# A stream of 512 KB units fetched as two transfers of 64 partitions each

**Trace summary.** The page is one execution under the profiler, slowest core; times in us unless marked ns, Lnnn a source line. Parts: engine busy times, 40 slices in busy tenths (PEclk is TensorE's granted clock), DMA queues, the critical chain, the costliest instruction groups (busy, mean ns, idle before and its releaser), DMA issues.

```text
span 771.6 us, 10353 instructions; the slowest of 8 cores (756.9 to 771.6 us)
## 1 busy us (share of the span) xinstructions
PE 704.0 (91%) x4258; PEld 430.7 (56%) x4258; DVE 233.5 (30%) x440; ACT 161.9 (21%) x304; POOL 57.7 (7%) x42
## 2 busy tenths in 40 slices
PE   4469999999999999979998999899999999999763
PEld 1146666655665665649773555566667777753110
DVE  0253243423654621184223003101401301035313
ACT  0324210231111121152223212221121111112010
POOL 0153300000000000051103001100000000000000
PEclk9758999999999999997899999999999999999997
DMA  8998987678999999998799999999999999999993
GB/s 257 326 302 272 298 245 195 171 218 239 249 257 270 253 284 269 277 282 260 233 325 320 336 318 319 332 332 320 329 323 325 321 297 313 286 279 308 332 338 119
DMA packets 60141, 218.54 MB, mean 283 GB/s; under 512 B 6848, under 2 KB 7104, under 8 KB 59840
## 3 DMA queue, kind: packets, MB, share of 16 engines
q1 hardware_dynamic: 60096, 217.89, 92.4%
HBM read 217.34 MB, written 0.52 MB: 282 GB/s over the span
## 4 chain that ended last, share of the span: by engine, by line
PE 78%; DMA 12%; DVE 6%; SPq 1%; ACT 1%; issue 1%; DVEq 0%; ACTq 0%
PE ps L845 28%; DMA raw<-stream 10%; PE ps L869 8%; PE ps L895 5%; PE ps L934 5%; PE ps L896 4%; PE ps L897 4%; PE ps L935 4%; PE ps L936 4%; PE ps L862 4%; PE ps L965 3%; PE ps L978 3%; DMA x_rows<-own_rows 3%; PE ps L957 1%; DVE xl L1119 1%; SPq L569 1%
## 5 line engine op out<-in xcount | busy, mean ns | idle before, releaser
L845 PE MATMUL ps<-raw,own 128*64 128x512 f32 x804 | 214.9, 633 | 22.8 <-DMA raw<-stream 22.8
L1173 DVE TENSOR_REDUCE zt<-ps 128x256 f32<-128x512 f32 x46 | 31.8, 691 | 227.5 <-PE ps L978 206.3
L845 PEld LDWEIGHTS ps<-raw,own 128*64 128x64 f32 x804 | 46.1, 139 | 82.5 <-issue 49.6
L869 PEld LDWEIGHTS ps<-q,raw 128*128 128x128 f32 x512 | 62.9, 200 | 31.2 <-issue 31.1
L934 PE MATMUL ps<-pt_hi,xh 128*128 128x256 f32 x256 | 75.6, 295 | 0.0
L869 PE MATMUL ps<-q,raw 128*128 128x64 f32 x512 | 66.9, 286 | 7.4 <-DVE q L1179 7.4
L935 PE MATMUL ps<-pt_lo,xh 128*128 128x256 f32 x256 | 72.3, 283 | 0.0
L936 PE MATMUL ps<-pt_hi,xl 128*128 128x256 f32 x256 | 72.3, 282 | 0.0
L706 ACT ACTIVATE tr<-ps,nw 128x256 fp32r<-128x256 f32 x80 | 34.4, 471 | 175.4 <-PE ps L869 141.1
L895 PE MATMUL ps<-xh,tr 128*128 128x512 f32 (+1 forms) x160 | 65.6, 410 | 0.0
L1235 DVE SCALAR_TENSOR_TENSOR tr<-ps,nw,tr 128x256 fp32r<-128x256 f32 x80 | 35.7, 480 | 97.1 <-ACT tr L706 96.8
(11 more groups left out here) (181 smaller groups left out, 701.9 us busy)
## 6 DMA issues: line engine op xcount, KB each, us to landing
raw<-stream SPq DMA_DIRECT2D x374, 512.0 KB, 8.3
raw_more<-stream SPq DMA_DIRECT2D x34, 512.0 KB, 10.6
x_rows<-own_rows SPq DMA_DIRECT2D x1, 1024.0 KB, 20.7
ik_raw<-ikw SPq DMA_DIRECT2D x1, 640.0 KB, 22.1
x_t<-own_t SPq DMA_DIRECT2D x1, 512.0 KB, 3.2
x_again<-own_rows SPq DMA_DIRECT2D x1, 512.0 KB, 14.8
post_b<-post_w SPq DMA_DIRECT2D x1, 512.0 KB, 16.9
out<-o_rows SPq DMA_DIRECT2D x4, 128.0 KB, 2.3
```

The lines of the kernel that those rows point to most:

```text
L845: ins = mm(ps[T * kk:T * kk + T, p % 2, :], rows[:, first + 2 * k + kk, :], w[:, GC * kk:GC * kk + GC], start=k == 0, stop=k == units_of(n ...
L869: ins = mm(key_psum(a, c)[:, T * h:T * h + T], w[:, col:col + P], q[:, first + h, :], start=True, stop=True)
```

**Starting point.**

- median of 3 runs: 770.3 us (769.57 to 777.32)
- profiled execution: 773.89 us, span of its slowest core 771.6 us
- span of the 8 cores: 756.9 to 771.6 us
- TensorE busy (matmul): 704.0 us, 91%
- VectorE, ScalarE, GpSimd busy: 30%, 21%, 7%
- moved by DMA: 218.54 MB, mean 283 GB/s
- share of 16 DMA engines, main queue: 92.4%
- chain that ended last: PE 78%, DMA 12%, DVE 6%

**Reference program.**

```python
z = rms_norm(x) @ w_in                     # split into the columns of all branches
y_ret = silu(rg) * group_norm(retention(rq, rk, rv))
y_dsa = silu(ag) * top_k_attention(aq, ak, av, iq, ik, iw)
y_mem = silu(mg) * cross_attention(mq, rms_norm(mem) @ w_mem_kv)
merged = sigmoid(g_ret) * (y_ret @ w_up_ret) + sigmoid(g_dsa) * (y_dsa @ w_up_dsa) \
       + sigmoid(g_mem) * (y_mem @ w_up_mem)
x = x + rms_norm(merged @ w_o)
```

**Change tried.** Each unit is fetched by two transfers, partitions 0 to 63 and 64 to 127 (T is 64, P is 128), each 256 KB in rows of 4 KB. Both add 16 to the slot's semaphore, so the waits for a unit want 32 for each use of the slot.

```diff
-                sp.dma_start(raw_place(u), stream[u]).then_inc(raw_in[slot], 16)
+                for rows in (slice(0, T), slice(T, P)):
+                    sp.dma_start(raw_place(u)[rows], stream[u, rows]).then_inc(raw_in[slot], 16)
...
-                act.wait_ge(raw_in[slot], 16 * (uses + 1))
+                act.wait_ge(raw_in[slot], 32 * (uses + 1))
...
-                pe.wait_ge(raw_in[slot], 16 * (uses + 1))
+                pe.wait_ge(raw_in[slot], 32 * (uses + 1))
```

**After the run.** Slower: a run takes 12.2% more time than it did.

The changed kernel took 885.9 us in the median of 4 runs (866.02 to 909.81), the kernel before 773.8 us beside it. The ratios given with an interval leave out executions in which one die was granted a lower clock than the other, or which took over 1.5% more than the kernel's fastest. So taken the ratio is 1.122, with a 95% interval of 1.107 to 1.137; it rests on 866.02 and 867.47 us of the changed kernel, the second from an execution beside the four. Its 880.24 and 891.48 us came with the same granted clocks, 0.93 to 0.95 on every core, so the spread from 866 to 891 us is the changed kernel's own, and between the medians the loss is 14%. The profiled execution took 891.48 us.

A forecast was written before the change was run, and what follows sets the result against it. The prediction took the kernel to be bound, or nearly, by its one stream of weights: 408 x 2.2 = 898 us plus some 30 us of head, other transfers and tail, 930 us in all, with 8 chances in 10 for 790 to 1090 us.

The forecast's parts named there:

- The kernel is bound by its stream, or close to it where the change acts: From 500 to 600 us DMA share 1.00, 1.6 us a unit; from 80 to 160 us 2.4 us, TensorE filling the time.
- 64 partitions fill slower: Late loads x_again and post_b: the second needed 2.7 us for 512 KB, against 1.6 us for a unit over 128 partitions.
- The rival: post_b's 2.7 us belongs to its repeated source row; a unit stays 1.6 us, time 770 or 765 us; within 1%: 0.12.
- The 16 engines are partly out of step, so a unit costs 2.2 us, between 1.6 and 2.7: In the weight stream, halves overlap in part: 2.2 us a unit, 408 x 2.2 = 898 us.
- the two bounds: Per unit of the stream: 1.6 us if halves overlap perfectly, 2.7 us if every half runs at post_b's rate, 1100 us.
- the 30 us of head, other loads and tail: Outside the weight stream: some 30 us of head, other transfers and tail, added to 898 us.
- Most stretches become bound by the stream: At 2.2 us a unit, most stretches of the kernel are bound by the stream.
- 408 more issues of 0.33 us cost nothing: On SyncE's queue, 135 us of added issues in all; it mostly waits for free buffers, so that alone costs nothing.

**Why the prediction held, and where its numbers were off.**

The cause of the loss, 12% between the fastest runs and 14% between the medians, is which partitions a transfer covers, not that there are twice as many. When each unit came as the even and then the odd partitions, with the same 816 transfers of 64 partitions and 256 KB, the kernel took 789.6 us, against 885.9 us with the lower and the upper 64 and 773.8 us with one transfer a unit. Split by columns instead, 816 transfers over all 128 partitions, it took 787.2 us. A packet, the 4 KB that a DMA engine writes into one partition, took 159 ns in the median before (mean 207), 258 ns with lower and upper halves (mean 255), and 159 ns again with even and odd ones (mean 206). Why a transfer to 64 neighbouring partitions slows the packets, by engines that hold each other up in pairs or otherwise, is inferred from the factor of two and not shown, as no trace says which engine wrote which partition.

- **The kernel is bound by its stream, or close to it where the change acts.** Right in the second half: from 500 to 600 us the slowest core has 253 GB/s instead of 326, and 590 matmuls instead of 770.
- **64 partitions fill slower.** Right, and it was the step that carried the forecast. It rested on one late 512 KB load into 64 partitions that landed 2.7 us behind its neighbour. The packets of the kernel before confirm it: 8 KB packets took 309 ns in the median in a load over 128 partitions and 632 ns in the two late loads over 64. The rival put the 2.7 us on the second load's source, one row of HBM read 64 times. That was wrong: in order of their start the first half of these packets took 625 ns and the last half 634 ns, so the load with distinct rows was as slow; and the halved stream, which repeats no row, had slow packets too.
- **The 16 engines are partly out of step, so a unit costs 2.2 us, between 1.6 and 2.7.** The cost came out between the two bounds as forecast, and its size a little too large. No row gave the 2.2; it was a choice between the bounds, and that it lay so near was in part luck. In the profiled execution the last fetch was issued at 857.4 us and landed some 20 us later: 877 / 408 = 2.15 us a unit on the slowest core, head and other loads included. From 500 to 600 us, at 253 GB/s, a unit took 2.07 us there, and 2.11 to 1.71 us over the eight cores. So the term of 2.2 us was too large by 0.1 us and more, and the 30 us of head, other loads and tail were partly counted within it. Against the median of 885.9 us the sum of 930 us was 5% too high, against the fastest runs, 866 and 867 us, 7%. That the engines run apart is seen in the semaphores: a transfer raises its semaphore in 16 steps, taken as one for each engine, and in the kernel before the first and the last of a unit came 1.9 to 4.3 us apart. That this gives the relief fits one run, but is not shown by itself: with two lower halves and then two upper halves the kernel took 938.9 us, against 883.3 us in the alternating order.
- **Most stretches become bound by the stream.** Only partly right. The DMA engines are full from 80 us on, but until 320 us TensorE works nearly as before, since that part had used a unit only every 1.9 to 2.4 us. At 320 us the slowest core of the changed kernel had issued 1448 matmuls, that of the kernel before 1470. Nearly all of the added time comes behind that point.
- **408 more issues of 0.33 us cost nothing.** Nearly so; the price was too low. An issue for 64 partitions took at least 0.47 us, where the least for 128 was 0.33. The median was 0.58 us against 0.33, but not for the shape alone: with units cut by columns, 816 transfers over 128 partitions, it was 0.51. Two issues, 1.2 us, are still less than the 2.1 us of a unit. With even and odd partitions an issue took 0.60 us in the median, and that run lost at most 2.5%; the run cut by columns lost 2.0% (1.1 to 2.9%), which the number of transfers or the shorter rows may have cost.

The Trainium skill, SBUF — State Buffer, section "Door 1: The DMA port swizzle", says that partitions 0 to 63 reach only 8 of 16 ports, as 64 to 127 reach the other 8. The doubled packets here agree with that. Its section "Can I just issue two DMAs to hit both halves?" says that two such transfers serialize, at 6% above one alone, and that only a transfer spanning all 128 partitions reaches all ports. On the first the measurement here is milder: in the long stream of alternating halves a unit took 1.7 to 2.1 us on the eight cores from 500 to 600 us, where the late load into 64 partitions had taken 2.7 us for as many bytes. On the second it agrees, if spanning is taken by reach and not by count: transfers of every other partition, which name 64 but reach from one end to the other, moved 316 to 329 GB/s.

What stays open is the last 1 to 2% of the two runs with 816 transfers that reach over all partitions. The interval with even and odd partitions, 0.998 to 1.025, includes no loss at all.

**What to carry to other kernels.**

Where a kernel lives from a stream, let each transfer reach over all partitions; if it must be cut in two, cut the columns or take every other partition, not the lower and the upper half. Look at how long one packet takes, not only at the DMA share: from 500 to 600 us the engines' busy share was 1.00 in the kernel before and 1.03 with the halves, at 326 and 253 GB/s, and over the whole run the mean packet took 207 ns in one and 255 ns in the other. A stretch that needs little data hides the loss, so price it only where the next unit is awaited.

**What the runs showed of the hardware.**

- A 4 KB packet took 159 ns in the median, and 258 ns in the halved stream, where 99% took no more than 318 ns, twice 159. The semaphore writes took 9 ns before and 14 ns after, so the 6528 added ones came to 6528 x 14 ns / 16 engines = 6 us of each engine's time.
- The cores, which do the same work, came apart in the profiled executions: 756.9 to 771.6 us before, 814.6 to 889.2 us after. Their mean 4 KB packet goes with it, 243 ns on the fastest core and 266 ns on the slowest.

```profile
core 0: 814.6 us, clock 0.950
...
core 7: 889.2 us, clock 0.936
```

- With units cut by columns, 256 KB a transfer was enough for 313 GB/s, with rows of 2 KB over all partitions. The Trainium skill, DMA: Bandwidth & Descriptors, section "Rules for kernel authors", asks for 128 partitions and at least 1 MiB a transfer; for the partitions this case agrees, for the size it shows little need while the queue holds many transfers: 512 KB a transfer gave 326 GB/s in the same stretch.
- TensorE pays twice. From 320 to 400 us and from 400 to 500 us it was busy 69.4 and 76.1 us on the slowest core (before 74.4 and 92.1 us), and its mean granted clock was 0.83 and 0.93 (before 0.89 and 1.00). The busy time of its matmuls over the whole run rose from 704.0 to 740.0 us for the same 4258.
